# Moving the base of an x buffer in SBUF by 64 bytes, with all that lies behind it

**Profile.** The page is one execution under the profiler, slowest core; times in us unless marked ns, Lnnn a source line. Parts: engine busy times, 40 slices in busy tenths (PEclk is TensorE's granted clock), DMA queues, the critical chain, the costliest instruction groups (busy, mean ns, idle before and its releaser), DMA issues. The chain is left out here.

```text
span 1630.9 us, 24816 instructions
## 1 busy us (share of the span) xinstructions
PE 1591.8 (98%) x10042; PEld 1403.1 (86%) x10042; DVE 1081.6 (66%) x1488; ACT 791.9 (49%) x1011; POOL 287.3 (18%) x247
## 2 busy tenths in 40 slices
PE   8999999999999999999999999999999999999997
PEld 7878878889998886899988888679999988889986
DVE  5868666578886576677455764366666655677854
ACT  5446555454433472544443463474333644356543
POOL 4654250000000000000002600016675000000000
PEclk9999999999999999999999999999999999999999
DMA  7654332187786351686544413000001355556543
GB/s 261 204 181 136 123 130 78 53 269 250 229 306 229 131 195 36 232 286 232 181 159 154 155 31 103 26 20 1 1 2 37 111 191 181 166 169 191 186 168 116
DMA packets 155392, 240.94 MB, mean 148 GB/s; under 512 B 12272, under 2 KB 80624, under 8 KB 155152
## 3 DMA queue, kind: packets, MB, share of 16 engines
q1 hardware_dynamic: 141632, 208.69, 38.7%
q0 software_dynamic: 6816, 27.08, 4.5%
q10 hardware_dynamic: 6832, 3.59, 0.8%
HBM read 238.29 MB, written 1.05 MB: 147 GB/s over the span
## 5 line engine op out<-in xcount | busy, mean ns | idle before, releaser
L218 DVE TENSOR_TENSOR wlo<-raw,whi 128x2048 fp32r<-128x2048 f32 x198 | 454.6, 2310 | 156.9 <-ACT whi L191 156.3
L191 ACT ACTIVATE whi<-raw 128x2048 fp32r<-128x2048 f32 x198 | 372.7, 1887 | 242.1 <-PE ps L352 163.1
L350 PE MATMUL ps<-xf,whi 128*128 128x256 f32 x1056 | 296.5, 281 | 2.9 <-DVE xf L500 1.0
L352 PE MATMUL ps<-xf,wlo 128*128 128x256 f32 x1056 | 295.5, 280 | 0.0
L351 PE MATMUL ps<-xf,whi 128*128 128x256 f32 x1056 | 295.5, 280 | 0.0
L350 PE MATMUL ps<-whi,xs 128*128 128x512 f32 x672 | 267.5, 398 | 2.2 <-DVE xs L500 1.1
L352 PE MATMUL ps<-whi,xs 128*128 128x512 f32 x672 | 262.2, 390 | 0.0
L351 PE MATMUL ps<-wlo,xs 128*128 128x512 f32 x672 | 261.7, 389 | 0.0
L350 PEld LDWEIGHTS ps<-xf,whi 128*128 128x128 f32 x1056 | 199.1, 189 | 5.5 <-issue 5.4
L352 PEld LDWEIGHTS ps<-xf,wlo 128*128 128x128 f32 x1056 | 200.4, 190 | 0.0
L351 PEld LDWEIGHTS ps<-xf,whi 128*128 128x128 f32 x1056 | 198.7, 188 | 0.0
(11 more groups left out here) (378 smaller groups left out, 2513.3 us busy)
## 6 DMA issues: line engine op xcount, KB each, us to landing
raw<-in_ffn_w_gate_up SPq DMA_DIRECT2D x88, 512.0 KB, 4.8
raw<-in_a_w_in SPq DMA_DIRECT2D x72, 512.0 KB, 4.5
raw<-in_w_in SPq DMA_DIRECT2D x60, 512.0 KB, 4.5
wide<-in_w_mod POOLq DMA_DIRECT2D x24, 1024.0 KB, 7.4
raw<-in_w_up SPq DMA_DIRECT2D x44, 512.0 KB, 4.5
raw<-in_ffn_w_down SPq DMA_DIRECT2D x40, 512.0 KB, 4.6
raw<-in_b_w_in SPq DMA_DIRECT2D x24, 512.0 KB, 4.4
raw<-in_w_down SPq DMA_DIRECT2D x20, 512.0 KB, 4.0
```

Source lines behind the costliest of these rows:

```text
L191: self.hi_ok.inc(act.activation(self.whi[:, h % NHI, 0:nk, :], self.raw[:, h % NRAW, 0:nk, :], ACT.Copy))
L218: self.lo_ok.inc(dve.tensor_tensor(self.wlo[:, h % NRAW, 0:nk, :], self.raw[:, h % NRAW, 0:nk, :], self.whi[:, h % NHI, 0:nk, :].bitcast(F ...
L350: pe.matmul(o, ahi, bhi, start=start, stop=False)
L352: return pe.matmul(o, alo, bhi, start=False, stop=stop)
```

**Old kernel.**

| | before |
|---|---|
| median of three runs | 1626.11 us |
| span of the profiled execution | 1630.9 us |
| PE busy | 1591.8 us (98%), 10042 matmuls |
| PE weight load busy | 1403.1 us (86%) |
| DVE busy | 1081.6 us (66%) |
| ACT busy | 791.9 us (49%) |
| POOL busy | 287.3 us (18%) |
| granted clock of TensorE | 9 tenths or more in all 40 slices |

**Reference program.**

```python
h = x
for i in range(2):
    hn = rms_norm(h, attn_norm[i])
    mix = dilated_attention_mixer(hn, ...) if i == 0 else gla_mixer(hn, ...)   # hn @ w_in, ..., @ w_out
    h = h + mix
    h = h + swiglu(rms_norm(h, ffn_norm[i]), w_gate_up[i], w_down[i])
# second block: hx @ w_in, hc @ w_in[:, :CTX_COLS], attention, gated delta rule, merge, conv_ffn
return rms_norm_2(x, final_norm_w)
```

**Change tried.**

`xs` begins at 448 modulo 512 in place of 0, so 64 bytes lower. The arena, and with it `wide`, `hid` and `wzs`, begins 64 bytes lower too. The offset of `xf` loses its own 64 bytes, so `xf` stays at the same address. The arena's end is given by the end of SBUF; its length grows by 64 bytes per partition.

```diff
     whi = place("whi", [P, NHI, HK, CW], F32R)
-    at[0] += -at[0] % 512
+    at[0] += (448 - at[0]) % 512
     xs = place("xs", [P, 4, KT, SEQ], F32R)
-    xf = nc.alloc_sbuf_tensor_at("xf", [P, 2, KT, SEQ], F32R, offset=at[0] - 4 * 4 * KT * SEQ - 64)
+    xf = nc.alloc_sbuf_tensor_at("xf", [P, 2, KT, SEQ], F32R, offset=at[0] - 4 * 4 * KT * SEQ)
     arena_at = at[0]
     arena_n = (nc.sbuf_usable_end - arena_at) // 4 // 8 * 8
```

**Estimate beforehand.** The prediction took TensorE to bound the kernel, through distances between matmul starts: 1626.1 - 2.5 (256 moving columns of xs) - 1 (arena and hid) = 1622.6 us, with a range of 1613 to 1630 us.

**Effect.** New time over old: 1.0033, so close to no change.

The kernel became slower. It took 1631.7 us (median of 11 runs, 1629.38 to 1641.29), against 1627.5 us for the kernel before (11 runs, 1625.6 to 1631.36). The ratio is 1.0033 with a 95% interval of 1.0019 to 1.0047, so 3 to 8 us lost. The spans of the two profiled executions are 1635.3 and 1630.9 us.

The account below looks back on a forecast made before the run.

Parts of the forecast that it names:

- TensorE bounds the kernel where the change acts: Wherever the change acts: TensorE busy for 98% of the span, so only the distance between matmul starts counts, not waits.
- With 256 columns moving, xs takes 120 ns and xf 113.3 ns, and the 6.5 ns are due to the address, for 384 matmuls 2.5 us: Matmuls with 256 moving columns of xs: the lower address saves 6.5 ns on each of 384, 2.5 us off the path.
- The other forms keep their distance, as there is more time to hide a weight load: Matmuls with 512 moving columns, xs moving or stationary, or hid stationary: durations 389 to 392 ns, distance taken as unchanged.
- The strongest way to the other side, xs as a bad stationary operand: Token form: 3 x 672 matmuls each lose 6.5 ns, 13 us, time about 1637 us; slower by over 0.3%: 0.12.
- About 1 us of gain from hid and the arena: Small float32 matmuls of attention and recurrences reading the arena, and hid: about 1 us gained, wide margin either side.

**Why the prediction was wrong.**

**The main cause of the loss.** TensorE hardly ever waits in the projections (under 3 us before any group of their matmuls), so the time is the sum of the distances from one matmul's start to the next, and these depend on how the address of x stands to that of the weights. The start of xs less that of the weight buffers, modulo 512 bytes, went from 256 to 192 bytes with the change, and that of hid too. With 512 columns of xs moving, a matmul then takes 233.0 ns in place of 226.6 (+2.5 us), with xs stationary 229.4 ns in place of 227.6 (+3.0 us over 2016 matmuls), and with hid stationary 229.6 ns in place of 227.0 (+2.0 us). The gain of the only form that got faster, 120.1 to 115.4 ns with 256 columns of xs moving, is 1.8 us. Together that is a loss of 5.7 us, and the measured ratio of 1.0033 (1.0019 to 1.0047) is one of 3 to 8 us. With xs alone moved, in a kernel whose feed-forward x was put where it has one level only, the loss was 5.7 us in the medians of four runs each, and 4.0 us in the profiles, without a stretch of low clock in one and a long wait in the other.

**TensorE bounds the kernel where the change acts: right.** PE is busy for 98% of the span before and after, and the time went into longer matmuls (PE busy 1591.8 to 1597.7 us).

**With 256 columns moving, xs takes 120 ns and xf 113.3 ns, and the 6.5 ns are due to the address, for 384 matmuls 2.5 us: right in its mechanism, too large.** 4.7 ns and 1.8 us were measured. The 113.3 ns taken for xf came from a stretch at the lower of that form's two levels. At 192 bytes between x and weights this form runs at 113.3 or 117.8 ns for whole stretches; at 256 bytes nine in ten of the 384 distances with xs are 120 ns, and there are no such stretches. One stretch was not the mean of the form with xf, which was 117.1 ns.

**The other forms keep their distance, as there is more time to hide a weight load: this step failed, and it decided the sign.** It was argued from durations of one line in three and from time to hide the load, with no pair of addresses at 512 columns. The form with 512 moving columns of xs lost 6.4 ns a matmul, more than any form gained, although it has 107 ns more for a weight load than the 256-column form. What helps 256 moving columns hurts 512.

**The strongest way to the other side, xs as a bad stationary operand, was named, with 0.12 for every outcome slower by over 0.3%.** It is part of what happened: 1.8 ns a matmul, not the 6.5 ns assumed, so 3.0 us and not 13. The loss of 2.5 us with 512 columns of xs moving was named nowhere.

**About 1 us of gain from hid and the arena: wrong in sign for hid.** With hid stationary the distance went from 227.0 to 229.6 ns, 2.0 us over 770 matmuls. With xs alone moved and the arena left in its place it stayed at 226.9 ns. The small matmuls on arena buffers were taken to gain; all matmuls on neither x nor hid together differ by 0.4 us.

**It is the relation of the two addresses, not x's own.** With weights, x and arena all 64 bytes lower, every form but that with xf moving was within 0.1 ns of before. With the weights 64 bytes higher and xs unmoved, the two forms with xs moving had the distances of after, 233.0 and 115.4 ns, and the kernel took 1.0053 (1.0034 to 1.0072) of before. That the read of the moving operand and the load of the next weights meet somewhere in SBUF would explain it; this is argued, as no row shows the two reads. The Trainium skill, "SBUF — State Buffer", section "Who interferes with whom", gives PE two independent read ports, one for the moving operand and one for the weight load, and says that PE never waits on anyone. As to other engines the trace agrees: from 1000 to 1050 us, before the change, VectorE was busy for 44% and ScalarE for 36% of the time, and every distance with 512 columns of xs moving was 226 or 227 ns. That the two operands of PE don't affect each other the traces don't bear out.

**What stays open.** With all buffers moved together the timed runs came out 0.5 to 4.6 us above before although the distances agreed. The level of xf in timed runs can't be seen, and the kernel before alone spread from 1624.56 to 1633.32 us over 23 runs; that xf makes this rest is likely, not shown. The lower clock can't make much of it: the mean granted clocks of the timed runs, 0.9973 with all buffers moved and 0.9977 before, differ by what is worth half a microsecond. Nor is it shown what sets the level of a stretch, or why the form with xs stationary was 0.9 ns longer with the weights moved up than with xs moved down. Only two values of the distance between the buffers were run, 192 and 256 bytes; that it counts modulo 512, and not modulo 256 or 128, is not shown, nor what any third value would give.

**What to carry to other kernels.**

Where TensorE is never idle, treat the distance between the moving and the stationary operand in SBUF, modulo 512 bytes, as one setting, and measure it for each form: 256 and 512 moving columns wanted opposite places here. An offset that paid for one buffer is not copied to another that is used in other forms; weigh the distance of each form by its count first (2016 + 384 + 792 matmuls lost here against 384 that gained). Read a form's distance as a mean over all its matmuls, since one stretch may be at one of several levels.

**What the runs showed of the hardware that was not expected.**

- Two levels at the same addresses: 256 moving float32r columns 192 bytes from the weights run at 113.3 or 117.8 ns, for stretches of many blocks, and another execution of the same program takes the other one. At 256 bytes there is one, 120.0 ns (97% of the 3168 distances with xf, nine in ten of the 384 with xs). Over xf the two levels are 3168 x 4.5 ns = 14 us apart.
- With 512 columns moving the order is reversed: 226.6 ns at 256 bytes, 233.0 ns at 192. The Trainium skill, "TensorE: Matmul & The Clock Gate", section "Back-to-back issue gap", gives N / 2.4 + 2.5 ns for an isolated matmul at the high clock, which as an estimate is 109.2 ns for 256 columns and 215.8 ns for 512, and about 131 ns for 512 columns in a sustained stream of weight loads and matmuls. The matmuls here are such a stream, of float32r operands, and the trace agrees with neither: the shortest level is 226.6 ns with 512 columns of xs moving and 113.3 ns with 256 columns.
- A busy TensorE fell to the lower clock level within single executions (7 distances of 427 ns near 524 us, before; 23 distances of 213 or 214 ns near 564 us, in the kernel with xs alone moved and xf at a multiple of 512). The second profile of the kernel before has none.
